# Windowed attention in an encoder layer: query windows of the end key tiles cut from 256 to 192

### Which function is being tuned?

```python
ATTN_GROUPS = ((128, 1), (512, 4), (2048, 16))   # (window, dilation) per head group
...
def dilated_window_attention(q, k, v, dilation, radius):
    L = S // dilation                            # length of a residue class: 2048, 512, 128
    ...
    s = jnp.einsum('brnqhd,brnkhd->brnhqk', qb, kb).astype(jnp.float32) * (Dh ** -0.5)
    mask = (jnp.abs(rel) <= radius)[None] & ((kpos >= 0) & (kpos < L))[:, None, :]
    s = jnp.where(mask[None, None, :, None], s, NEG_INF)
    lse = jax.nn.logsumexp(s, axis=-1)
    p = jnp.exp(s - lse[..., None])
    o = jnp.einsum('brnhqk,brnkhd->brnqhd', p.astype(v.dtype), vb)
```

### What does the change do?

`window` gives a tile's first query and the number of queries per run, `columns` the column in the bank at which each tile of a step begins. An end tile has 192 columns: 4 x 4 runs of 12 in dilation 1 (16 before), 4 runs of 48 in dilation 4 (64 before). The first and the last step of dilation 1, and all 8 steps of dilation 4, have one such tile, so exponential and mask cover 448 columns there. The constant masks shrink from 2560 to 2304 bf16 columns.

```diff
+def window(g, n):
+
+    if g == 2:
+        return 0, 128
+    last, step = (NT - 1, 4) if g == 0 else (3, 16)
+    at = n if g == 0 else n % 4
+    lo = max(2 * step * at - step, 0)
+    return lo, min(2 * step * at + 3 * step, 2 * step * (last + 1)) - lo
+
+def columns(i):
+
+    jp, hh, g, tl = GROUPS[i]
+    at = [0]
+    for n in tl:
+        at.append(at[-1] + window(g, n)[1] * (16, 4, 1)[g])
+    return at
...
-        masks = bfv(O_C1, 1280)
+        masks = bfv(O_C1, 1152)
...
-        def qwin(g, n):
-            if g == 0:
-                return min(max(8 * n - 4, 0), 112)
-            return min(max(32 * (n % 4) - 16, 0), 64)
...
                     for m, n in enumerate(tl):
-                        o = where(step)[:, m * W:(m + 1) * W]
+                        o = where(step)[:, at[m]:at[m + 1]]
+                        a0, w = window(g, n)
                         if g == 0:
-                            r = Qv[:, :, :, a0:a0 + 16]
+                            r = Qv[:, :, :, a0:a0 + w]
...
                         elif g == 1:
-                            r = Qv[:, n // 4, :, a0:a0 + 64]
+                            r = Qv[:, n // 4, :, a0:a0 + w]
...
+                        a0, na = window(g, n)
+                        p = pt[:, at[m]:at[m + 1]]
                         if g == 0:
                             for c in range(4):
-                                mm = e.matmul(bank(c).rearrange("p (b a) -> p b a", b=4)[:, :, a0:a0 + 16], lhsT=lh,
-                                              rhs=pt[:, m * W + c * 64:m * W + (c + 1) * 64].rearrange("p (b a) -> p b a", b=4),
+                                mm = e.matmul(bank(c).rearrange("p (b a) -> p b a", b=4)[:, :, a0:a0 + na], lhsT=lh,
+                                              rhs=p.rearrange("p (c b a) -> p c b a", c=4, b=4)[:, c, :, :],
                                               start=(n == 0), stop=False, skip_group_check=True)
                         elif g == 1:
-                            mm = e.matmul(bank(n // 4).rearrange("p (b a) -> p b a", b=4)[:, :, a0:a0 + 64], lhsT=lh,
-                                          rhs=pt[:, m * W:(m + 1) * W].rearrange("p (b a) -> p b a", b=4),
+                            mm = e.matmul(bank(n // 4).rearrange("p (b a) -> p b a", b=4)[:, :, a0:a0 + na], lhsT=lh,
+                                          rhs=p.rearrange("p (b a) -> p b a", b=4),
                                           start=False, stop=False, skip_group_check=True)
...
-                    e.activation(out=PT[i % 6], in_=where(("S", i)), func=AF.Exp, scale=0.125).then_inc(taken(("S", i))[0], 1)
+                    w = columns(i)[-1]
+                    e.activation(out=PT[i % 6][:, 0:w], in_=where(("S", i))[:, 0:w], func=AF.Exp,
+                                 scale=0.125).then_inc(taken(("S", i))[0], 1)
...
-                    m0 = 2048 if g == 2 else g * 1024 + (0 if tl[0] % nt == 0 else (512 if tl[-1] % nt == nt - 1 else 256))
-                    e.tensor_tensor(out=PT[i % 6], in0=PT[i % 6], in1=masks[:, m0:m0 + 512], op=ALU.mult).then_inc(mask_done, 1)
+                    w = columns(i)[-1]
+                    m0 = 1792 if g == 2 else g * 896 + (0 if tl[0] % nt == 0 else (448 if tl[-1] % nt == nt - 1 else 192))
+                    e.tensor_tensor(out=PT[i % 6][:, 0:w], in0=PT[i % 6][:, 0:w], in1=masks[:, m0:m0 + w],
+                                    op=ALU.mult).then_inc(mask_done, 1)
```

More of the change, by code:

```diff
@@ L495, in build_program @@
     c_cs = din("c_cs", (32, 4096))
-    c_pk = din("c_pk", (128, 1728))
+    c_pk = din("c_pk", (128, 1600))
     c_icnt = din("c_icnt", (1, 64))
@@ L781, in _ @@
                     slot = u % 4
-                    W = 512 // len(tl)
+                    at = columns(i)
                     if first_of_unit(i):
@@ L790, in _ @@
                     for m, n in enumerate(tl):
-                        o = where(step)[:, m * W:(m + 1) * W]
+                        o = where(step)[:, at[m]:at[m + 1]]
+                        a0, w = window(g, n)
                         if g == 0:
-                            a0 = qwin(0, n)
-                            r = Qv[:, :, :, a0:a0 + 16]
+                            r = Qv[:, :, :, a0:a0 + w]
                             o = o.rearrange("p (c b a) -> p c b a", c=4, b=4)
                         elif g == 1:
-                            a0 = qwin(1, n)
-                            r = Qv[:, n // 4, :, a0:a0 + 64]
+                            r = Qv[:, n // 4, :, a0:a0 + w]
                             o = o.rearrange("p (b a) -> p b a", b=4)
@@ L821, in _ @@
                         lh = Vf[w % 4][:, (nv * 2 + jp % 2) * 192 + hh * 64:(nv * 2 + jp % 2) * 192 + hh * 64 + 128]
+                        a0, na = window(g, n)
+                        p = pt[:, at[m]:at[m + 1]]
                         if g == 0:
-                            a0 = qwin(0, n)
                             for c in range(4):
-                                mm = e.matmul(bank(c).rearrange("p (b a) -> p b a", b=4)[:, :, a0:a0 + 16], lhsT=lh,
-                                              rhs=pt[:, m * W + c * 64:m * W + (c + 1) * 64].rearrange("p (b a) -> p b a", b=4),
+                                mm = e.matmul(bank(c).rearrange("p (b a) -> p b a", b=4)[:, :, a0:a0 + na], lhsT=lh,
+                                              rhs=p.rearrange("p (c b a) -> p c b a", c=4, b=4)[:, c, :, :],
                                               start=(n == 0), stop=False, skip_group_check=True)
                         elif g == 1:
-                            a0 = qwin(1, n)
-                            mm = e.matmul(bank(n // 4).rearrange("p (b a) -> p b a", b=4)[:, :, a0:a0 + 64], lhsT=lh,
-                                          rhs=pt[:, m * W:(m + 1) * W].rearrange("p (b a) -> p b a", b=4),
+                            mm = e.matmul(bank(n // 4).rearrange("p (b a) -> p b a", b=4)[:, :, a0:a0 + na], lhsT=lh,
+                                          rhs=p.rearrange("p (b a) -> p b a", b=4),
                                           start=False, stop=False, skip_group_check=True)
                         else:
-                            mm = e.matmul(bank(n // 4)[:, (n % 4) * 128:(n % 4 + 1) * 128], lhsT=lh, rhs=pt[:, m * W:(m + 1) * W],
+                            mm = e.matmul(bank(n // 4)[:, (n % 4) * 128:(n % 4 + 1) * 128], lhsT=lh, rhs=p,
                                           start=False, stop=(m == len(tl) - 1), skip_group_check=True)
@@ L1446, in _ @@
                                     in_=c_cs[:, q * 1024:(q + 1) * 1024]).then_inc(cs_in[q], 16)
-            e.dma_start(out=f32v(O_C1, 1280), in_=c_pk[:, 448:1728]).then_inc(mask_in, 16)
+            e.dma_start(out=f32v(O_C1, 1152), in_=c_pk[:, 448:1600]).then_inc(mask_in, 16)
             e.dma_start(out=f32v(O_C1 + 4608, 320), in_=c_pk[:, 128:448]).then_inc(misc_in, 16)
@@ L1528, in _constants, with m0, m1 @@
     ii = np.arange(128)[:, None, None, None]
-    a16 = np.arange(16)[None, None, None, :]
     b4 = np.arange(4)[None, None, :, None]
     c4 = np.arange(4)[None, :, None, None]
[L1533 to L1538, removed]
+    def m0(a, b):
+        q = 16 * np.arange(a, b)[None, None, None, :] + 4 * b4 + c4
+        return (np.abs(ii - q) <= 64).astype(f32).reshape(128, -1)
+    def m1(a, b):
+        q = 4 * np.arange(a, b)[None, None, :] + np.arange(4)[None, :, None]
+        return (np.abs(ii[:, 0] - q) <= 64).astype(f32).reshape(128, -1)
     m2 = (np.abs(i_ - c_) <= 64).astype(f32)
-    c_mask = np.concatenate([m0(0), m0(-4), m0(-4), m0(-8), m1(0), m1(-16), m1(-16), m1(-32), m2, m2, m2, m2], axis=1)
+    c_mask = np.concatenate([m0(0, 12), m0(-4, 12), m0(-4, 12), m0(-4, 8),
+                             m1(0, 48), m1(-16, 48), m1(-16, 48), m1(-16, 32), m2, m2, m2, m2], axis=1)
     bits = np.concatenate([rot, ident, band.reshape(128, -1), c_mask], axis=1).astype(f32).view(np.uint32) >> 16
```

### What did one profiled run look like?

The page is one execution under the profiler, slowest core; times in us unless marked ns, Lnnn a source line. Parts: engine busy times, 40 slices in busy tenths (PEclk is TensorE's granted clock), DMA queues, the critical chain, the costliest instruction groups (busy, mean ns, idle before and its releaser), DMA issues.

```text
span 1121.7 us, 19671 instructions; the slowest of 8 cores (1118.7 to 1121.7 us)
## 1 busy us (share of the span) xinstructions
PE 1085.4 (97%) x6896; PEld 591.7 (53%) x6896; DVE 509.5 (45%) x807; ACT 478.0 (43%) x904; POOL 95.5 (9%) x133
## 2 busy tenths in 40 slices
PE   3999999999999999999999999999999999999997
PEld 2857565558765885444444444444444444444443
DVE  4753657665367675343447777222111111222222
ACT  5535577766576666322225888211111111222221
POOL 6620000000000000001000000111111000000000
PEclk9999999999999999999999999999999999999999
DMA  9951211121132205616005751655555220343331
GB/s 238 209 84 20 39 20 20 20 39 20 20 57 39 41 3 85 122 20 94 1 1 176 219 151 57 94 75 75 76 76 76 39 37 1 99 121 109 110 108 57
DMA packets 31918, 82.66 MB, mean 74 GB/s; under 512 B 4016, under 2 KB 4272, under 8 KB 31696
## 3 DMA queue, kind: packets, MB, share of 16 engines
q0 software_dynamic: 18768, 36.31, 22.4%
q1 hardware_dynamic: 13056, 45.10, 13.7%
HBM read 100.93 MB, written 16.78 MB: 105 GB/s over the span
## 4 chain that ended last, share of the span: by engine, by line
PE 85%; ACT 6%; DVE 3%; issue 3%; DMA 2%; ACTq 0%; DVEq 0%; SPq 0%
PE ps L664 48%; PE ps L912 14%; PE ps L732 7%; PE ps L802 3%; PE ps L863 2%; PE ps L857 2%; PE ps L744 2%; ACT arena L1049 2%; PE ps L707 2%; DMA arena<-x 2%; PE ps L825 1%; PE ps L830 1%; ACT arena L978 1%; DVE arena L1263 1%; PE ps L834 1%
## 5 line engine op out<-in xcount | busy, mean ns | idle before, releaser
L664 PE MATMUL ps<-arena 128*128 128x512 bf16 x2944 | 673.7, 379 | 2.0 <-ACT arena L978 0.9
L664 PEld LDWEIGHTS ps<-arena 128*128 128x128 bf16 x2944 | 284.9, 98 | 323.3 <-issue 4.6
L912 PE MATMUL ps<-arena 128*128 128x512 bf16 x704 | 152.1, 379 | 0.0
L1289 DVE TENSOR_TENSOR arena<-ps,arena 128x512 bf16<-128x512 f32 x76 | 52.6, 692 | 207.5 <-PE ps L664 206.8
L1099 ACT ACTIVATE arena<-ps 128x512 f32<-128x512 f32 x76 | 45.4, 597 | 213.0 <-PE ps L664 212.9
L1000 ACT ACTIVATE arena<-ps 128x512 bf16<-128x512 f32 x160 | 95.3, 596 | 65.0 <-PE ps L802 62.8
L912 PEld LDWEIGHTS ps<-arena 128*128 128x128 bf16 x704 | 68.9, 98 | 83.1
L978 ACT ACTIVATE arena<-ps 64x512 bf16<-64x512 f32 (+1 forms) x134 | 79.5, 593 | 50.7 <-PE ps L707 49.4
L732 PE MATMUL ps<-arena 128*128 128x256 bf16 x768 | 97.1, 279 | 1.4 <-ACT arena L978 1.0
L1154 DVE TENSOR_TENSOR arena<-ps,arena 128x512 bf16<-128x512 f32 x96 | 66.4, 692 | 70.3 <-PE ps L664 69.6
L1176 DVE TENSOR_TENSOR arena<-arena 128x512 bf16<-128x512 bf16 x160 | 65.8, 420 | 54.8 <-ACT arena L1000 53.8
(11 more groups left out here) (86 smaller groups left out, 825.8 us busy)
## 6 DMA issues: line engine op xcount, KB each, us to landing
arena<-x SPq DMA_DIRECT2D x32, 512.0 KB, 6.7
y<-arena SPq DMA_DIRECT2D x31, 512.0 KB, 3.9
arena<-y SPq DMA_DIRECT2D x16, 512.0 KB, 5.4
arena<-w_qk POOLq DMA_DIRECT2D x24, 256.0 KB, 6.3
arena<-w_fg POOLq DMA_DIRECT2D x22, 256.0 KB, 5.3
arena<-w_fu POOLq DMA_DIRECT2D x22, 256.0 KB, 7.2
arena<-w_fd POOLq DMA_DIRECT2D x11, 512.0 KB, 9.4
arena<-w_gt POOLq DMA_DIRECT2D x16, 256.0 KB, 5.9
```

Source lines behind the costliest of these rows:

```text
L664: m = e.matmul(where(key), lhsT=lhs, rhs=rhs, start=(c == 0), stop=(c == 7))
L912: m = e.matmul(where(key), lhsT=hid[f][:, i * 128:(i + 1) * 128], rhs=Wd[:, f, HALF[half]], start=(f == 0), stop=(f == NF - 1))
L1289: e.tensor_tensor(out=hid[f][:, tb * 512:(tb + 1) * 512], in0=where(("ff", f, tb, 1)), in1=sring[n % 4], op=ALU.mult).then_inc(taken(("ff" ...
```

### How long did it take before?

| what | value |
|---|---|
| median of 3 runs | 1124.4 us (1122.98 to 1146.23) |
| the profiled execution | 1123.27 us |
| its span, slowest core | 1121.7 us (cores 1118.7 to 1121.7) |
| TensorE matmuls busy | 1085.4 us, 97% of the span |
| TensorE weight loads busy (overlap the matmuls) | 591.7 us, 53% |
| VectorE busy | 509.5 us, 45% |
| ScalarE busy | 478.0 us, 43% |
| chain that ended last | TensorE 85%, ScalarE 6%, VectorE 3%, issue 3%, DMA 2% |
| granted TensorE clock, mean of a core | 0.997 to 0.999 |

### What happened to the run time?

Run time stayed within half a per cent, down by 0.21%.

The changed kernel took 1122.4 us (median of 12 runs, lowest 1119.53), the kernel before beside it 1124.05 us (median of 12 runs, lowest 1122.96). The ratio is 0.9979, with a 95% interval of 0.9969 to 0.9989: about 2.4 us faster, between 1.2 and 3.5.

A forecast was written before the change was run, and what follows sets the result against it. The prediction took TensorE to bound the kernel where the change acts. Savings of 2.2 us on scores and 1.7 and 0.5 us on values sum to 4.4 us, giving 1120.0 us, range 1116.5 to 1124.0.

The forecast's parts named there:

- TensorE bounds the kernel where the change acts: Between 200 and 400 us TensorE is busy 96.65 and 98.77 us per 100, VectorE 61 to 65, ScalarE 65 to 68.
- 4.4 us of columns: 80 end tiles drop 64 of 256 query columns: scores save 2.2 us, second-group values 1.7, first-group values 0.5.
- I count nothing for exponentials and masks: Narrower exponentials and masks save at most 6 us of ScalarE and 4 us of VectorE, almost all off the path.
- So work taken from TensorE comes off the end: In the attention, work taken from TensorE shortens the kernel, 4.4 us in all; work taken from VectorE or ScalarE hardly does.
- The feared slower side: Narrower masks take 692 ns, 22 us more on VectorE, a quarter reaching TensorE as waits, giving 1125.5 us.

### Why was the prediction right in direction and a little high?

**Main cause.** 80 end tiles drop 64 of their 256 columns on TensorE, the engine that sets the pace of the attention, and it is done 3.86 us sooner: from the first score matmul to the last value matmul (the stretch, below) it takes 351.89 us where it took 355.75, on all eight profiled cores alike, and what comes behind takes as long as before. With exponentials and masks put back to 512 columns, so that only TensorE's part was left, the stretch took 352.2 to 352.5 us on seven of eight cores (3.4 us gained; on the eighth the clock dipped); with exponentials and masks alone narrowed it took 355.36 us (0.4 us gained).

**"TensorE bounds the kernel where the change acts": right.** Taking 4.3 us off ScalarE and 2.8 us off VectorE, with TensorE's work as before, moved the time by a ratio of 0.9997 (0.9987 to 1.0008), which can't be told from nothing.

**"4.4 us of columns": slightly high.** By busy time the scores gave 2.1 us (forecast 2.2), the values of dilation 4 1.7 us (1.7), the values of dilation 1 0.3 us (0.5). The last term was mis-sized: it took a quarter off 29 ns, which is 7 ns, but a matmul of 48 columns is followed by the next after 25 ns (median in the trace of the changed kernel), so each of the 64 saves 4 ns. The Trainium skill (TensorE: Matmul & The Clock Gate, section Back-to-back issue gap) puts an issue floor of about 25 ns under matmuls of up to 64 columns. The trace agrees at 48 columns, with 25 ns; at 64 columns it has 29 ns, above that floor.

**"I count nothing for exponentials and masks": nearly right.** They are worth 0.4 us of the stretch, by TensorE's waits for them. The stretch on one core each of the kernel before, the changed kernel, the changed kernel with wide exponentials and masks, and the kernel before with narrow ones (start and end, length, then the busy time of PE, PEld, DVE, ACT, POOL; clock, DMA share, GB/s):

```profile
80.30:436.10 355.80, 345.89 (x3193) 235.54 (x3194) 221.86 (x429) 229.39 (x394) 15.83 (x28) 1.00 0.20 31
81.30:433.20 351.90, 341.94 (x3192) 233.19 (x3193) 218.90 (x429) 224.97 (x394) 15.92 (x28) 1.00 0.21 31
80.30:432.60 352.30, 341.97 (x3192) 233.13 (x3193) 221.79 (x429) 229.13 (x394) 15.88 (x28) 1.00 0.19 31
80.00:435.20 355.20, 345.67 (x3192) 235.33 (x3193) 218.92 (x429) 225.02 (x394) 15.84 (x28) 1.00 0.21 31
```

TensorE is idle there for 9.9, 10.0, 10.3 and 9.5 us. Its narrower matmuls take 3.9 us off its busy time whether exponentials and masks are narrow or wide. Left wide, these make it wait 0.4 us longer; narrowed alone, they make it wait 0.4 us less. In the whole change the idle time is what it was, so the 3.86 us are TensorE's busy time, and the narrower exponentials and masks keep its waits from growing.

**"So work taken from TensorE comes off the end": the step that was missing a term.** It does on each core, but the metric is the slowest of eight, and its start holds none of the dropped columns. The prediction took the whole sum off the median (1124.4 to 1120.0 us); the slowest core gained 2.4 us (ratio 0.9979, 0.9969 to 0.9989), and 2.7 us when measured again (0.9976, 0.9965 to 0.9986). The rest went into the distance between the average core and the slowest: in that second measurement the average core gained 3.75 us, and the distance grew from 1.39 to 2.41 us. In the two profiled executions it can be seen directly: the slowest core's first score matmul came at 81.3 us after and 80.3 us before, and -3.9 + 1.0 is -2.9 us where its span changed by -2.7. Ahead of the first score TensorE transposes the normalised input tiles. The last of these transposes (the second of the two starts in a row) began at 53.4 us on the slowest core after and at 52.4 us on the slowest before:

```profile
L704 PE MATMUL ps<-arena x128: 216/219/314, 9.0 to 53.4; 128*128 128x128 bf16 x128
```

```profile
L688 PE MATMUL ps<-arena x128: 216/219/314, 9.8 to 52.4; 128*128 128x128 bf16 x128
```

From there to the first score it is 27.9 to 28.3 us on 60 of the 64 profiled cores of all kernels, so nearly all of the scatter arises ahead of that. The transposes wait for the tiles, for 20.5 us on the slowest core after:

```profile
PE ps L704 <- DVE arena L1153: 20.5, 7, 9.0
```

and 18.0 us on the slowest core before:

```profile
PE ps L688 <- DVE arena L1136: 18.0, 7, 9.8
```

On other cores of the two kernels that wait is anything from 15.9 to 21.2 us, so it belongs to neither, and by itself it doesn't give the lateness: a core of the changed kernel that waited 18.4 us had its first score at 81.4 us. What makes the tiles late is not shown. Nor is the smaller constant block, by another layout of the data, shown to slow the average core: the kernel before with the small block had a mean span of 1120.51 us against 1120.61 (11 and 23 runs), and the changed kernel with the block padded back 1117.21 us against 1117.36 (only 2 and 7 runs). Why the slowest core of the changed kernel was further from the average in its 15 runs (by 0.8 to 5.0 us; 0.6 to 5.1 in the 36 of the kernel before) is open.

**The feared slower side did not come.** It was that narrow masks would fall to the 692 ns of an fp32 operation. They took 384 ns instead of 420, and narrow exponentials 543 instead of 596. The Trainium skill (ScalarE: Activation LUTs, section Step-by-step: what each stage is for) gives 0.833 ns per element, from which 53 ns is the estimate for 64 columns. The trace agrees: 596 - 543 = 53 ns.

### What carries over to other kernels?

On an engine that is 97% busy with a fixed order, dropped columns are worth their columns: count them at the distance between starts, as measured at the new width (here nine tenths of the forecast came). Shorter work on the engines beside it adds little, but it keeps the waits from growing. When the sum is a few microseconds, weigh it against the scatter of the part that the change doesn't touch, since the time is that of the slowest core: one stretch compared core by core shows 3.9 us cleanly where the times show 2.4. Before a small gap is put down to a cause, measure the pair side by side; a difference of 0.8 us between the changed kernel and its twin with a larger constant block, taken on two occasions, was 0.15 us side by side.

### What did the runs show of the hardware that was not expected?

In 3 of the 40 profiled cores whose end tiles were narrow on TensorE, the granted clock dipped once near the end of the attention, and the stretch from the first score to the last value matmul took 1.4 to 1.6 us longer (353.5 and 353.5 us instead of 351.9, and 353.8 instead of 352.4 with wide exponentials and masks). Busy time by stretch on one of them, the slowest core (1120.5 us) of the changed kernel when measured again (PE, PEld, DVE, ACT, POOL; clock, DMA share, GB/s):

```profile
415.00:420.00 5.00, 4.45 (x71) 3.74 (x68) 3.50 (x9) 2.23 (x5) 0.75 (x1) 1.00 0.01 3
420.00:425.00 5.00, 4.35 (x37) 2.65 (x38) 2.15 (x6) 2.19 (x4) 0.00 (x0) 0.70 0.83 125
425.00:430.00 5.00, 5.00 (x45) 3.00 (x44) 2.22 (x6) 3.12 (x6) 0.00 (x0) 0.96 0.49 90
```

The timeline of TensorE there (L779 belongs to the pooling branch, L680 is a projection, L817 the scores):

```profile
419.17 0.56 PE L779 MATMUL ps<-arena 128*128 128x8 bf16 x12 [0.55 <-ACT arena L1016]
...
421.98 0.78 PE L779 MATMUL ps<-arena 128*128 128x128 bf16 x12 [0.55 <-ACT arena L1016]
422.62 1.87 PE L680 MATMUL ps<-arena 128*128 128x512 bf16 x4
424.28 0.58 PE L817 MATMUL ps<-arena 128*128 128x256 bf16 x2
```

and on a core of the same execution without a dip (L789 is pooling too):

```profile
421.43 1.03 PE L680 MATMUL ps<-arena 128*128 128x512 bf16 x4
422.30 0.38 PE L789 MATMUL ps<-arena 128*128 128x512 bf16 x1
```

Four matmuls of 512 columns take 1.66 us (422.62 to 424.28) in the one and 0.87 us in the other: half the rate, so 1.2 GHz in place of 2.4. Ahead of the fall TensorE had small matmuls and two waits of 0.55 us. The core without a dip had the same matmuls there and waits of 0.55 and 0.47 us, so these waits don't decide it alone. The Trainium skill (TensorE: Matmul & The Clock Gate, section What's actually happening) lists these two levels and gives the lower one to idle time. The halved rate fits the levels; what brought the dip, no run shows. None of the 24 profiled cores with 256 columns showed such a dip. With 3 cases of 40 against 0 of 24, whether narrower tiles make it likelier stays open.

Three cores, all in the two profiled executions of the changed kernel, lost time in the start. Their first score came 29.0, 29.9 and 30.2 us after the last transpose of the input, where 60 of 64 cores have 27.9 to 28.3, and between the two a projection of the values (L748) waited 0.8, 1.7 and 2.0 us, at 54 to 55 us. TensorE's waits at that line (in total, times, longest) on the first of these cores, which also had the dip shown above, and on the last, with first scores at 81.6 and 81.7 us:

```profile
PE ps L748 <- DMA arena<-w_v: 1.1, 1, 1.1
PE ps L748 <- issue: 0.8, 1, 0.8
```

```profile
PE ps L748 <- issue: 2.0, 1, 2.0
```

For the late waits the profile names no releaser. The wait of 1.1 us for a transfer of weights came at 18.7 us, ahead of the last transpose. Such a wait has no visible cost: a core of the kernel before that waited 2.0 us there had the earliest first score of its eight (77.4 us). No core of the other kernels had a late wait of 0.2 us or more at this line; with 3 cases of 16 against 0 of 48, whether the change has a part in it stays open.
